# Own scan moved from VectorE to GpSimd, products taken by PSUM bank, and another order of TensorE's work in the mixer

## The chip, the cores and the metric

The kernel runs on all 8 cores of one Trainium2 chip in one launch. The time is device microseconds of the slowest core. The cores do not talk to each other: each owns 128 of the 1024 latent tokens and 16 of the 128 context tokens, and computes what it needs of the others itself. TensorE is PE in the profile (its weight loads PEld), VectorE is DVE, ScalarE is ACT, GpSimd is POOL, SyncE is SP. All data are fp32; each fp32 matmul stands in the trace as two MATMUL records.

## The reference

One layer of a diffusion backbone, for latents and context (D = 1024), cut to its lines:

```python
h = rmsnorm(x) * (1 + sc1) + sh1                   # six modulation vectors from c and ada_w (1024 x 6144)
z = h @ w_in                                       # 512 ssm, 256 pool, 512 conv columns
# S5: 32 groups of 16 channels, 64 complex states each, forward and backward
h_t = lam_bar * h_(t-1) + b_bar @ u_t              # both directions, latents start from cached states
y_ssm = gelu(C @ h + d * u); y_ssm *= sigmoid(y_ssm @ w_glu + b_glu)
y = concat(y_ssm, pool(u_pool), conv(u_conv)) @ w_out
x = x + g1 * y
x = x + g2 * ((silu(h2 @ w1) * (h2 @ w3)) @ w2)    # h2 is modulated rmsnorm(x), D_FF = 2816
return rmsnorm(x) * final_g, final context states
```

## The kernel before

**The states.** A core splits its 128 latents into 16 chunks of 8 tokens. `chunk_states(n)` (L707, matmul L719, n = 0 to 7) gives what each chunk adds to the states: 16 small matmuls of 32 columns. ACT copies them to `st` (`v_evac`). `scan` (L1479) then walks over 15 steps, each four operations on 128x128 elements with a wait between the dependent ones; it runs on DVE in four pieces, (1,4), (4,9), (9,12), (12,16), between other work of the loop below. `fins`, the final context states, is copied when it is done (L1605), and ACT copies the context states to `stf` after that.

**The other cores' tokens.** The states at the edges of the core's block come from the seven far blocks ("slots" i = 0 to 6). For each slot PE computes the projection `z_far(i)` (L628), `weigh(i)` (L649: 64 or 128 records, sixteen groups of columns in PSUM banks 2 and 3), DVE makes `products(i)` (L1461: two operations on 128x1024 elements over both banks), PE sums them in `gather(i)` (L662 to L666), ACT copies, PE turns (`gather_turn`, L673), ACT makes `Fe` (`end_sides`, L1048), and a chain step adds it to `F`: `F = F * hop + Fe`. Chain steps 0 to 3 (`LINK = 4`) run on GpSimd (L457 to L462), 4 to 6 on DVE (`far_step`, L1464). The PE loop L817 goes over i = 2 to 6 with `z_far(i)`, `gather(i-2)`, `weigh(i-1)` and work between: convolution means, `lag_kernels(n)` (L676; n = 3 in i = 5, before `gather(3)`), which need `output_weights` (L1410, DVE, two in each of the steps i = 2 to 4, two ahead of the loop), and two modulation chunks `ada` (L500, each four matmuls of 512 columns).

**Behind the lag kernels.** ACT writes each lag kernel to memory (`kb_out`, 64 when all four are written); GpSimd, after its chain step 3, loads them as `toep` in 16 loads (L471), and later adds positions to `xres` (L477).

**After the last slot.** DVE forms `edge` and the entering states `stf` (L1615 to L1630, `entered` 2 for the first half, 4 for the second). PE runs `outputs_of_inputs(m)` (L730) and `outputs_of_states(m)` (L742, 64 records of 64 columns for each m) for m = 0 to 3; ACT applies the gelu (`y_rows`), DVE turns it (`yT`); then the GLU (L885), the output projection `out_half` (L863) and the feed forward (L930, L945, L956).

**The weights** come as chunks of 1 MB through a ring (L322), issued by SP in a fixed order, each when its slot's last user is done. The 16 modulation chunks of the second set use two slots in turn, so chunk 6 can be loaded when chunk 4 has been used. After chunk 15 follow AT_GLU, AT_OUT (for out halves 0 and 1), two loads of `xres` (L373), and AT_OUT+1 (out halves 2 and 3), +2, +3 and the feed forward's.

All engines' orders are written out by hand; they meet by semaphores alone. The order of PE's work just before the loop is:

```python
        ada(ada2 + 4)
        ada(ada2 + 5)
        for c in range(8):
            chunk_states(c)
        far_squares(2)
        ada(ada2 + 6)
        ada(ada2 + 7)
```

Of the kernel before, what the change touches and what calls it, by code (L numbers as in the profile page):

```python
# [16 lines left out]
ALU = mybir.AluOpType  # L17

NCORES = 8
P = 128  # L20
D = 1024
KT = D // P
# [3 lines left out]
FAR = NCORES - 1  # L26
# [15 lines left out]
LINK = 4  # L42
# [14 lines left out]
SR = 2 * SD  # L57
# [84 lines left out]
def build(nc, A, O):  # L142
# [136 lines left out]
    def sem(name):  # L279
        if name not in sems:  # L280
            sems[name] = nc.alloc_semaphore(name)
        return sems[name]
# [110 lines left out]
    def _(pool):  # L393
# [56 lines left out]
                                    dview(z_dram, 16 * g0 * CH * CHW + s * CHW, [[CH * CHW, 16], [16 * CH * CHW, ng], [1, CHW]])).then_inc(sem(f"u8{half}_in"), 16)  # L450


        pool.wait_ge(sem("chain_ready"), 1)
        for i in range(LINK):
            f = lambda flip: view(F, Q if flip else 0, [[2 * Q, 2], [-Q if flip else Q, 2], [1, Q]])
            t0, t1 = (view(kc, K_INV + 4 * Q * e, [[2 * Q, 2], [Q, 2], [1, Q]]) for e in range(2))
            TT(t0, f(False), view(hop, i * Q, [[0, 2], [0, 2], [1, Q]]), ALU.mult).then_inc(sem("pool_step"), 1)  # L457
            n_pool[0] += 1
            step(TT(t1, f(True), view(hops, 2 * i * Q, [[0, 2], [Q, 2], [1, Q]]), ALU.mult))
            step(TT(F[:, :, :, :], t0, t1, ALU.add))  # L460
            pool.wait_ge(sem("e_sides"), 2 * i + 2)
            TT(F[:, 0, :, :], F[:, 0, :, :], Fe[i % 2][:, :, :], ALU.add).then_inc(sem("f_added"), 1)  # L462
            pool.wait_ge(sem("f_added"), i + 1)
# [30 lines left out]
    def _(pe):  # L494
# [136 lines left out]
        def weigh(i):  # L631

            both = i >= SAME
            if both:
                pe.wait_ge(sem("u_sides"), 2 * (i - SAME) + 2)
            else:
                pe.wait_ge(sem("u_made"), i + 1)
            if i == 0:
                pe.wait_ge(sem("wb_evac"), 16)
                pe.wait_ge(sem("window"), 3)  # L640
                pe.wait_ge(sem("sig"), 1)
                pe.wait_ge(sem("lam_evac"), 16)
            else:
                pe.wait_ge(sem("prods"), 2 * i)
            for pg in range(4):
                for t_ in range(2 if both else 1):
                    for j in range(4):
                        q = 4 * pg + j
                        last = mm(bv(2, 256 * pg, [[1, 256]], 32 * j, 32), uf[i % 2][t_][:, 32 * q:32 * q + 32], lam[:, t_, q, :, :], start=(t_ == 0), stop=(t_ == 1 or not both))  # L649
            last.then_inc(sem("p_done"), 1)  # L650

        def gather(i):
# [154 lines left out]
        z_far(1)  # L807
        weigh(0)
        pool_linear()
        ada(ada2 + 4)  # L810
        ada(ada2 + 5)
        for c in range(8):
            chunk_states(c)
        far_squares(2)
        ada(ada2 + 6)
        ada(ada2 + 7)
        for i in range(2, FAR):  # L817
            far_mean(i)
# [47 lines left out]

        pe.wait_ge(sem("mixed"), 4)
        pe.wait_ge(sem("ada_row"), 3)
        for m in range(3):
            out_half(m, range(4, KT))  # L870
        outputs_of_states(0)
        outputs_of_states(1)
        outputs_of_states(2)
        pe.wait_ge(sem("y_rows"), 2)
        outputs_of_inputs(3)
        outputs_of_states(3)
        pe.wait_ge(sem("y_rows"), 6)
        out_half(3, range(4, KT))
# [409 lines left out]
    def _(dve):  # L1288
# [164 lines left out]
        def products(i):  # L1453
# [6 lines left out]
            for r in range(2):  # L1460
                TT(view(prod[r], 0, [[256, 4], [P, 2], [1, P]]), bv(2, 0, [[256, 4], [P, 2], [1, P]]),  # L1461
                   view(brow[g % 2], r * 4 * P, [[P, 4], [0, 2], [1, P]]), ALU.mult).then_inc(sem("prods"), 1)

        def far_step(i):  # L1464

            if i == LINK:
# [6 lines left out]
            dve.wait_ge(sem("e_sides"), 2 * i + 2)  # L1473
            TT(F[:, 0, :, :], F[:, 0, :, :], Fe[i % 2][:, :, :], ALU.add).then_inc(sem("f_added"), 1)
            dve.wait_ge(sem("f_added"), i + 1)

        n_scan = [0]

        def scan(lo, hi):  # L1479

            for j in range(lo, hi):
                cur = lambda flip: view(st, (SR if flip else 0) + SPOS * j, [[-SR if flip else SR, 2], [SD + (BL - 2 * j) * SPOS, 2], [1, Q]])
                nxt = view(st, SPOS * (j + 1), [[SR, 2], [SD + (BL - 2 * j - 2) * SPOS, 2], [1, Q]])
                lr = view(lam8, 0, [[0, 2], [Q, 2], [1, Q]])
                li = view(lam8, 2 * Q, [[2 * Q, 2], [Q, 2], [1, Q]])
                h3, t3 = (view(t, 0, [[2 * Q, 2], [Q, 2], [1, Q]]) for t in (held, turn))
                step(TT(t3, li, cur(True), ALU.mult), TT(h3, lr, cur(False), ALU.mult))
                step(TT(t3, t3, nxt, ALU.add))
                step(TT(nxt, h3, t3, ALU.add))

        for n in (8, 16):
            powers(n, 0)
# [77 lines left out]
        for i in range(2, FAR):  # L1570
# [2 lines left out]
                modulation(1, 4)  # L1573
            if i < 5:
                output_weights(2 * i - 2)
            else:
                scan(*((1, 4), (9, 12))[i - 5])
            if i < 6 and i - 2 >= LINK:
                far_step(i - 2)
            products(i - 1)  # L1580
            if i == 4:
                dve.wait_ge(sem("ln_root"), 1)
                step(nc.vector.reciprocal(lnr[:, :], lnr[:, :]))
# [10 lines left out]
            if i == 3:  # L1594
                for d in range(2):
                    for r in range(2):
                        kept = view(step8, (4 * r + d) * BL * NPAIR, [[NPAIR, BL], [1, NPAIR]])
                        others = view(step8, ((2 + r) * BL + (BL - 1) * d) * NPAIR, [[-NPAIR if d else NPAIR, BL], [1, NPAIR]])
                        STT(kept, others, first_side(1 - d), kept, ALU.mult, ALU.add).then_inc(sem("steps"), 1)
            if i == 5:  # L1600
                scan(4, 9)
            if i == 6:
                far_step(i - 2)
                scan(12, BL)
        nc.vector.tensor_copy(view(fins, 0, [[Q, 2], [NPAIR, 2], [1, NPAIR]]), view(st, BL * SPOS + NPAIR, [[SR, 2], [SPOS, 2], [1, NPAIR]])).then_inc(sem("finals"), 2)  # L1605
        far_step(FAR - 2)
        products(FAR - 1)
        modulation(2, 4)
        STT(gsc[:, 1, :, :], modc[:, 32:40, :], 1.0, view(pv, V_N2, [[1, KT], [0, 2]]), ALU.add, ALU.mult).then_inc(sem("gsc"), 1)
        far_step(FAR - 1)  # L1610
# [267 lines left out]
```

## Time and profile before

| what | value |
|---|---|
| median of 3 runs | 402.05 us (401.67 to 403.1) |
| the profiled execution: its time | 401.23 us |
| its span, slowest core (6) | 399.7 us (other cores from 397.2) |
| PE busy | 350.8 us (88%), 3332 matmul records |
| PEld busy | 272.5 us (68%) |
| DVE busy | 219.9 us (55%), 471 instructions |
| ACT busy | 118.7 us (30%) |
| POOL busy | 60.3 us (15%), 98 instructions |
| DMA | 84.47 MB, 211 GB/s over the span |

Busy time says how much an engine worked; the idle time in brackets in a row, with what it waited for, says who was late. "issue" as a releaser is time in which the engine waited for nothing that the profile shows. In the views "x" is the number of instructions, and times are from the start of the span.

### The profile page before, as it was taken

What the parts mean: (1) busy time and instruction counts of PE and PEld (TensorE: products, weight loads), DVE (VectorE), ACT (ScalarE), POOL (GpSimd) and SP (SyncE); (2) the same over time, 40 slices, a digit from 0 to 9 for tenths busy, and PEclk for the clock granted to TensorE, in tenths of its full rate; (3) what the DMA queues carried; (4) which work ended last, traced back from release to release, by engine and by line L of the source; (5) the groups of instructions that cost most, each with busy time, mean ns of one, the idle gap of its engine ahead of it and who ended that gap; (6) DMA issues with size and microseconds to landing.
All of it is one profiled execution on the core that took longest, in us unless ns stands there. A gap on an engine that the chain in (4) does not pass through costs nothing.

```text
span 399.7 us, 8819 instructions; the slowest of 8 cores (397.2 to 399.7 us)
## 1 busy us (share of the span) xinstructions
PE 350.8 (88%) x3332; PEld 272.5 (68%) x3332; DVE 219.9 (55%) x471; ACT 118.7 (30%) x285; POOL 60.3 (15%) x98
## 2 busy tenths in 40 slices
PE   0474899999996999999977759999999999999994
PEld 0221798865555444465534549899999999999993
DVE  2889999999989877996677652324000000000015
ACT  3330734565713332543151314222000000000024
POOL 2200067451010021020900200620000000000000
PEclk9997799999998899999998878999999999999998
DMA  7999997248835526537799893897778888884001
GB/s 185 322 340 323 298 337 262 82 82 239 238 111 177 202 76 252 211 87 283 92 104 282 237 351 107 257 294 255 295 239 282 259 280 265 266 276 146 2 0 59
DMA packets 17080, 84.47 MB, mean 211 GB/s; under 512 B 3216, under 2 KB 5520, under 8 KB 8336
## 3 DMA queue, kind: packets, MB, share of 16 engines
q1 hardware_dynamic: 14608, 80.28, 61.9%
q0 software_dynamic: 1280, 2.62, 5.9%
q10 hardware_dynamic: 1152, 1.02, 0.8%
q8 instruction: 27, 0.44, 0.5%
q14 instruction: 13, 0.11, 0.1%
HBM read 82.28 MB, written 1.64 MB: 210 GB/s over the span
## 4 chain that ended last, share of the span: by engine, by line
PE 74%; DVE 11%; DMA 5%; issue 5%; ACT 3%; POOL 1%; DVEq 1%; SPq 0%; ACTq 0%; POOLq 0%
PE banks L945 18%; PE banks L956 10%; PE banks L628 9%; PE banks L930 4%; PE banks L586 4%; PE banks L863 4%; PE banks L598 4%; PE banks L511 3%; PE banks L649 3%; DMA ring<-in_weights 3%; DMA xW<-in_x 2%; PE banks L719 2%; PE banks L530 2%; PE banks L563 1%; DVE prod L1461 1%
## 5 line engine op out<-in xcount | busy, mean ns | idle before, releaser
L945 PE MATMUL banks<-h,ring 128*128 128x144 f32 x576 | 72.0, 286 | 0.0
L945 PEld LDWEIGHTS banks<-h,ring 128*128 128x128 f32 x576 | 71.2, 190 | 0.0
L1685 DVE TENSOR_TENSOR fT<-gs,banks 128x144 f32<-128x144 f32 x18 | 5.5, 304 | 99.2 <-ACT gs L1272 99.2
L628 PE MATMUL banks<-ring,xf 128*128 128x512 f32 x112 | 49.6, 596 | 0.0
L956 PE MATMUL banks<-fT,ring 128*128 128x144 f32 x320 | 40.8, 286 | 0.0
L956 PEld LDWEIGHTS banks<-fT,ring 128*128 128x128 f32 x320 | 39.9, 190 | 0.0
L628 PEld LDWEIGHTS banks<-ring,xf 128*128 128x128 f32 x112 | 20.7, 190 | 23.4 <-issue 23.4
L1272 ACT ACTIVATE gs<-banks 128x144 f32<-128x144 f32 x18 | 5.2, 291 | 99.6 <-PE banks L945 99.6
L511 PE MATMUL banks<-ring,condT 128*2 128x512 f32 x192 | 25.2, 634 | 6.6 <-DMA ring<-in_weights 6.6
L530 PE MATMUL banks<-sq,ones_d 128*128 128x336 f32 x16 | 7.8, 654 | 15.4 <-ACT sq L1128 15.4
L649 PE MATMUL banks<-lam,u 128*32 128x256 f32 x320 | 19.8, 397 | 0.0
L586 PE MATMUL banks<-xW,ring 128*128 128x208 f32 x96 | 19.0, 349 | 0.2 <-ACT xW L1136 0.2
L1437 DVE SCALAR_TENSOR_TENSOR cacc<-va,pv,cacc 128x176 f32<-128x176 f32 x60 | 19.1, 398 | 0.0
L1461 DVE TENSOR_TENSOR prod<-banks,brow 128x1024 f32<-128x1024 f32 x14 | 16.5, 1220 | 4.1 <-PE banks L649 2.2
L586 PEld LDWEIGHTS banks<-xW,ring 128*128 128x128 f32 x96 | 16.9, 195 | 1.2 <-issue 1.2
L511 PEld LDWEIGHTS banks<-ring,condT 128*2 128x2 f32 x192 | 4.3, 87 | 19.0 <-issue 18.7
L530 PEld LDWEIGHTS banks<-sq,ones_d 128*128 128x128 f32 x16 | 3.7, 269 | 19.0 <-issue 19.0
L930 PE MATMUL banks<-xg,ring 128*128 128x146 f32 x128 | 16.6, 288 | 0.0
L930 PEld LDWEIGHTS banks<-xg,ring 128*128 128x128 f32 x128 | 16.1, 189 | 0.5 <-issue 0.5
L649 PEld LDWEIGHTS banks<-lam,u 128*32 128x32 f32 x320 | 10.0, 114 | 8.4 <-issue 3.1
L598 PE MATMUL banks<-xW,ring 128*128 128x256 f32 x64 | 14.6, 381 | 0.0
L1040 ACT ACTIVATE kc<-banks 128x256 f32<-128x256 f32 x7 | 2.7, 383 | 38.8 <-PE banks L666 38.8
(257 smaller groups left out, 564.1 us busy)
## 6 DMA issues: line engine op xcount, KB each, us to landing
ring<-in_weights SPq DMA_DIRECT2D x67, 1024.0 KB, 7.4
xf<-in_x SPq DMA_DIRECT2D x7, 512.0 KB, 3.7
toep<-kb_dram POOLq DMA_DIRECT2D x16, 128.0 KB, 9.4
brow<-in_rows SPq DMA_DIRECT2D x3, 512.0 KB, 24.2
xW<-in_x SPq DMA_DIRECT2D x1, 1344.0 KB, 9.6
out_tokens<-res SPq DMA_DIRECT2D x2, 288.0 KB, 2.3
braw<-in_bc SPq DMA_DIRECT2D x1, 512.0 KB, 17.0
cc<-in_bc SPq DMA_DIRECT2D x1, 512.0 KB, 24.5
```

Of the source, the lines that this page charges most:

```text
L511: last = mm(B[7][32 * q:32 * q + 2, :], condT[:, k, :], ring[SLOT[i]][:, 512 * q:512 * q + 512], start=(k == 0), stop=(k == KT - 1))
L530: mm(B[6][:, 0:NEAR], ones_d[:, :], sq[k % 2][:, 0:NEAR], start=(k == 0), stop=(k == KT - 1)).then_inc(sem("summed"), 1)
L586: last = mm(B[t][:, 0:WIN], w_tile(i, 8 * (t % 2) + k), xW[:, k, 0:WIN], start=(k == 0), stop=(k == KT - 1))
L598: last = mm(B[m % 2][:, 0:2 * P], w_tile(i, 8 * (m % 2) + k), view(xW, k * NEAR + C_OWN, [[WIN - C_OWN, 2], [1, P]]), start=(k == 0), stop ...
L628: last = mm(B[i % 2][:, :], xf[i % 2][:, k, :], w_rows(k), start=(k == 0), stop=(k == KT - 1))
L649: last = mm(bv(2, 256 * pg, [[1, 256]], 32 * j, 32), uf[i % 2][t_][:, 32 * q:32 * q + 32], lam[:, t_, q, :, :], start=(t_ == 0), stop=(t_ ...
L863: last = mm(B[O_BANK[m]][:, c:c + TOK], w_tile(i, 8 * (m % 2) + k), rhs, start=(k == 4 and (m == 0 or m > 2)), stop=(k == 3), skip_group_c ...
L930: last = mm(B[f][:, RAW * e:RAW * e + RAW], w_tile(i, KT * e + k), xg[:, k, :], start=(k == 0), stop=(k == KT - 1))
L945: last = mm(B[f % 4][:, TOK * e:TOK * e + TOK], w_tile(i, KT * e + k), h2[:, k, :], start=(k == 0), stop=(k == KT - 1))
L956: last = mm(B[4 + m // 3][:, TOK * (m % 3):TOK * (m % 3) + TOK], w_tile(i, KT * e + m), fT[f % 4][:, :], start=(f == 0 and m % 3 == 0), st ...
L1437: tapped = STT(cacc[j][:, :], src, w, cacc[j][:, :], ALU.mult, ALU.add)
L1461: TT(view(prod[r], 0, [[256, 4], [P, 2], [1, P]]), bv(2, 0, [[256, 4], [P, 2], [1, P]]), view(brow[g % 2], r * 4 * P, [[P, 4], [0, 2], [1, ...
```

## The change

- GpSimd gets `scan`, with its temporaries in `kc` where its chain steps have theirs. It waits for `chain_ready` and for all eight `v_evac`, then runs (1,5), (5,9), (9,13), (13,16), one piece ahead of each of its chain steps 0 to 3, and sets `scanned` after the last. DVE's scan is gone; DVE waits for `scanned` before it copies `fins`.
- DVE's `products` for slots 5 and 6 become `products_in_halves`: two operations of 128x512 on bank 2 when the first half of `weigh` is done (`p_half`), then two on bank 3 (`p_done`). The last one now stands before `far_step(5)`.
- PE: modulation chunks 4, 5 and 6 stand after chunk states 1, 3 and 5; chunk 7 stays after `far_squares(2)`.
- PE: `out_half(2)` goes between the outputs of states 0 and 1, and `outputs_of_inputs(3)` ahead of the outputs of states 2.

```diff
+        def scan(lo, hi):                     # GpSimd
+            for j in range(lo, hi):
+                TT(t3, li, cur(True), ALU.mult).then_inc(sem("pool_step"), 1)
+                n_pool[0] += 1
+                step(TT(h3, lr, cur(False), ALU.mult))
+                step(TT(t3, t3, nxt, ALU.add))
+                step(TT(nxt, h3, t3, ALU.add))
         pool.wait_ge(sem("chain_ready"), 1)
+        pool.wait_ge(sem("v_evac"), 8)
         for i in range(LINK):
+            scan(*((1, 5), (5, 9), (9, 13), (13, BL))[i])
+            if i == LINK - 1:
+                pool.sem_inc(sem("scanned"), 1)
...
+                if pg == 1 and i >= 5:        # weigh
+                    last.then_inc(sem("p_half"), 1)
...
-        ada(ada2 + 4)
-        ada(ada2 + 5)
         for c in range(8):
             chunk_states(c)
+            if c in (1, 3, 5):
+                ada(ada2 + 4 + c // 2)
         far_squares(2)
-        ada(ada2 + 6)
         ada(ada2 + 7)
...
-        for m in range(3):
-            out_half(m, range(4, KT))
+        out_half(0, range(4, KT))
+        out_half(1, range(4, KT))
         outputs_of_states(0)
+        out_half(2, range(4, KT))
         outputs_of_states(1)
-        outputs_of_states(2)
         pe.wait_ge(sem("y_rows"), 2)
         outputs_of_inputs(3)
+        outputs_of_states(2)
         outputs_of_states(3)
...
+        def products_in_halves(i):            # DVE
+            g = GROUP_OF[i]
+            dve.wait_ge(sem(f"rows{g % 2}_in"), 32 if g == 2 else 16)
+            dve.wait_ge(sem("e_rows"), i)
+            for h in range(2):
+                dve.wait_ge(sem("p_done"), i + 1) if h else dve.wait_ge(sem("p_half"), i - 4)
+                for r in range(2):
+                    last = TT(view(prod[r], 512 * h, ...), bv(2 + h, 0, ...), view(brow[g % 2], ...), ALU.mult)
+                    if h:
+                        last.then_inc(sem("prods"), 1)
...
-            else:
-                scan(*((1, 4), (9, 12))[i - 5])
...
-            products(i - 1)
+            if i < 6:
+                products(i - 1)
+            else:
+                products_in_halves(i - 1)
...
-            if i == 5:
-                scan(4, 9)
             if i == 6:
                 far_step(i - 2)
-                scan(12, BL)
+        dve.wait_ge(sem("scanned"), 1)
         nc.vector.tensor_copy(fins ...)
+        products_in_halves(FAR - 1)
         far_step(FAR - 2)
-        products(FAR - 1)
```

## Rows read from the trace of the kernel before

**Rows 1.** The chain of waits: shares of the span by engine.

```profile
PE 74%; DVE 11%; DMA 5%; issue 5%; ACT 3%; POOL 1%; DVEq 1%; SPq 0%; ACTq 0%; POOLq 0%
```

**Rows 2.** Timeline, PE, 115 to 134 us: start, length, engine, line, operation, [idle before <-releaser].

```profile
115.18 1.90 PE L511 MATMUL banks<-ring,condT 128*2 128x512 f32 x16
117.01 7.50 PE L719 MATMUL banks<-u,wb 128*64 128x32 f32 x234
128.05 1.49 PE L719 MATMUL banks<-u,wb 128*64 128x32 f32 x22 [3.54 <-issue]
131.23 2.96 PE L511 MATMUL banks<-ring,condT 128*2 128x512 f32 x16
```

**Rows 3.** DMA: queue 8 from 125.8 to 127 us; the ring load issued from 116 to 117.

```profile
q8 instruction: 1, 0.02, 4.9%
ring<-in_weights SPq DMA_DIRECT2D x1, 1024.0 KB, 7.2
```

**Rows 4.** Timeline, POOL: one chain step and the toep loads.

```profile
158.56 0.46 POOL L457 TENSOR_TENSOR kc<-F,hop 128x128 f32<-128x128 f32 x1
158.97 0.97 POOL L459 TENSOR_TENSOR kc<-F,hops 128x128 f32<-128x128 f32 x1
160.09 0.79 POOL L460 TENSOR_TENSOR F<-kc 128x128 f32<-128x128 f32 x1
191.05 8.89 POOL L471 DMA_DIRECT2D toep<-kb_dram  x16 [0.68 <-POOL F L462]
```

**Rows 5.** Timeline, DVE: waits for z_far and output weights.

```profile
141.58 0.75 DVE L1451 SCALAR_TENSOR_TENSOR u<-banks,rt,zshift 128x512 f32<-128x512 f32 x1 [2.08 <-PE banks L628]
155.44 0.75 DVE L1451 SCALAR_TENSOR_TENSOR u<-banks,rt,zshift 128x512 f32<-128x512 f32 x1 [1.67 <-PE banks L628]
158.65 0.98 DVE L1424 TENSOR_TENSOR wc<-wc_tmp,wc 128x576 f32<-128x576 f32 x1 [0.46 <-DVE wc L1422]
159.55 1.01 DVE L1425 TENSOR_TENSOR wc<-wc,wc_tmp 128x576 f32<-128x576 f32 x1
181.93 0.75 DVE L1425 TENSOR_TENSOR wc<-wc,wc_tmp 128x576 f32<-128x576 f32 x1
```

**Rows 6.** Timeline, DVE: products(5), two scan steps' first operation, the last F add.

```profile
208.12 2.36 DVE L1461 TENSOR_TENSOR prod<-banks,brow 128x1024 f32<-128x1024 f32 x2 [0.31 <-DVE st L1489]
213.16 0.29 DVE L1487 TENSOR_TENSOR turn<-lam,st 128x128 f32<-128x128 f32 x1
214.56 0.29 DVE L1487 TENSOR_TENSOR turn<-lam,st 128x128 f32<-128x128 f32 x1
225.50 0.23 DVE L1474 TENSOR_TENSOR F<-F,Fe 128x64 f32<-128x64 f32 x1 [2.26 <-ACT Fe L1048]
```

**Rows 7.** Timeline, PE, 185 to 241 us.

```profile
185.90 0.65 PE L696 MATMUL banks<-wc,bblk 128*32 128x128 f32 x16
189.22 3.66 PE L649 MATMUL banks<-lam,u 128*32 128x256 f32 x64
206.04 1.90 PE L511 MATMUL banks<-ring,condT 128*2 128x512 f32 x16
210.73 0.64 PE L662 MATMUL banks<-prod,kc 128*32 128x256 f32 x8 [2.79 <-DVE prod L1461]
213.04 4.73 PE L649 MATMUL banks<-lam,u 128*32 128x256 f32 x64
221.70 0.76 PE L662 MATMUL banks<-prod,kc 128*32 128x256 f32 x8 [2.90 <-DVE prod L1461]
230.44 2.27 PE L742 MATMUL banks<-wc,stf 64*32 64x128 f32 x128 [1.59 <-DVE stf L1630]
237.19 1.08 PE L742 MATMUL banks<-wc,stf 64*32 64x128 f32 x22 [2.74 <-issue]
241.11 1.94 PE L863 MATMUL banks<-ymp,ring 128*128 128x144 f32 x8
```

**Rows 8.** DMA: the ring load issued from 216.6 to 217.6 us.

```profile
ring<-in_weights SPq DMA_DIRECT2D x1, 1024.0 KB, 10.1
```

More of the change, by code:

```diff
@@ L450, in _ @@
                                     dview(z_dram, 16 * g0 * CH * CHW + s * CHW, [[CH * CHW, 16], [16 * CH * CHW, ng], [1, CHW]])).then_inc(sem(f"u8{half}_in"), 16)
+        def scan(lo, hi):
+            for j in range(lo, hi):
+                cur = lambda flip: view(st, (SR if flip else 0) + SPOS * j, [[-SR if flip else SR, 2], [SD + (BL - 2 * j) * SPOS, 2], [1, Q]])
+                nxt = view(st, SPOS * (j + 1), [[SR, 2], [SD + (BL - 2 * j - 2) * SPOS, 2], [1, Q]])
+                lr = view(lam8, 0, [[0, 2], [Q, 2], [1, Q]])
+                li = view(lam8, 2 * Q, [[2 * Q, 2], [Q, 2], [1, Q]])
+                h3, t3 = (view(kc, K_INV + 4 * Q * e, [[2 * Q, 2], [Q, 2], [1, Q]]) for e in range(2))
+                TT(t3, li, cur(True), ALU.mult).then_inc(sem("pool_step"), 1)
[3 more added lines that the diff above has]
+                step(TT(nxt, h3, t3, ALU.add))
         pool.wait_ge(sem("chain_ready"), 1)
+        pool.wait_ge(sem("v_evac"), 8)
         for i in range(LINK):
+            scan(*((1, 5), (5, 9), (9, 13), (13, BL))[i])
+            if i == LINK - 1:
+                pool.sem_inc(sem("scanned"), 1)
             f = lambda flip: view(F, Q if flip else 0, [[2 * Q, 2], [-Q if flip else Q, 2], [1, Q]])
@@ L1462, in products @@
                    view(brow[g % 2], r * 4 * P, [[P, 4], [0, 2], [1, P]]), ALU.mult).then_inc(sem("prods"), 1)
+        def products_in_halves(i):
[5 more added lines that the diff above has]
+                for r in range(2):
+                    last = TT(view(prod[r], 512 * h, [[256, 2], [P, 2], [1, P]]), bv(2 + h, 0, [[256, 2], [P, 2], [1, P]]),
+                              view(brow[g % 2], (4 * r + 2 * h) * P, [[P, 2], [0, 2], [1, P]]), ALU.mult)
+                    if h:
+                        last.then_inc(sem("prods"), 1)
         def far_step(i):
@@ L1475, in far_step @@
             dve.wait_ge(sem("f_added"), i + 1)
[L1477 to L1489, printed above, removed]
         for n in (8, 16):
```

## The prediction

> **What bounds the kernel now.** I read the chain of waits first: TensorE (PE) holds 74% of it, VectorE (DVE) 11% [rows 1]. So the profile has to be read for the places where PE waits, and there are three. (1) In the chunk states PE runs 234 small matmuls, stands 3.54 us with "issue" as the releaser, and runs the last 22 [rows 2]. (2) From 206 us on DVE is late: the gather of slot 5 waits 2.79 us for products, the gather of slot 6 2.90 us [rows 7]. (3) In the outputs of states PE waits 1.59 us for DVE's stf and, 42 matmuls into group 2, 2.74 us for "issue" [rows 7]. After 2.8 us and more of idle PE runs at 1.2 GHz for a few us: the 64 matmuls of weigh(6) take 4.73 us against 3.66 in weigh(4), the two modulation chunks after the chunk states 2.96 against 1.90 us [rows 2, 7].
>
> All times below are of the profiled execution, 401.2 us (span 399.7); the median of the runs is 402.05, 0.8 above it.
>
> **Chunk states with modulation chunks between.** PE's work is the same: 256 small matmuls and four chunks, before 115.2 to 134.2. The stall is in the supply of instructions: the next block of the instruction queue q8 is carried after 125.8 and PE goes on at 128.05 [rows 2, 3]; ahead of it were two ring loads, issued when chunks 4 and 5 had been used (116 and 117). After, four chunk states and one chunk are through at about 120; the next block is asked for there as before, but PE now reaches the same instruction about 1.9 us later, and only one ring load is ahead. What is late next is the third chunk: its ring slot comes free when chunk 4 is used (118.0), the load takes 7.2 us [rows 3], so it is there at 125.2, where PE would be at 122.7. Then 0.9 for the chunk, 1.9 for two chunk states (128.0), evacuation 0.8, squares 0.5, last chunk 0.9: 130.2 against 134.2, so -4. Bounds: no gain, if the block is as late as now (PE then stalls some 3.5 us further on); -5.
>
> The Trainium skill ("Runtime: NRT & Kernel Launch", section Instruction fetch mechanics) says that crossing a 16 KiB block costs one DMA tail bump, "mostly hidden", since the sequencer dispatches slower than blocks arrive. By that rule these edits to PE's order would be worth nothing; the trace disagrees, with stalls of 3.54 and 2.74 us in [rows 2, 7], and I go by the trace.
>
> **The scan on GpSimd.** DVE loses 15 steps of 1.40 us [rows 6], 21 us between 186 and 217. GpSimd gains 60 operations of the form of its chain step (128x128). Three of those take 0.46, 0.97 and 0.79 us and last 2.3 us together [rows 4], so a scan step of four costs about 3.1 us. Bounds: 1.8 (four at 0.46) to 4.5 (four at 1.12, start to start). Fifteen make 46 us, with four chain steps of about 2.9 us 58 us, from 127.3 (the last chunk state evacuated, 3 earlier than now) to about 187. This work lies beside PE; its price is in two places.
>
> First, it slows DVE. Where GpSimd's second operation ran, DVE's weight products were 0.98 and 1.01 us long [rows 5], where their twin at 181.93 is 0.75 [rows 5]. So one GpSimd operation beside a DVE operation costs DVE 0.2 us; the bounds are 0 (beside a product from PSUM I take none) and 0.5 (0.25 plus the start that came 0.3 late). Such DVE work meets 45 of GpSimd's operations (one for each of the five instructions of the eight output_weights, five beside the last taps); eight of them are chain steps that are there now, 37 are new: +7.4 us on DVE up to 183. Against it stand DVE's waits for PE that go, 2.08 and 1.67 us [rows 5]. The last output weights end at 182.7 - 3.75 + 7.4 = 186.3. lag_kernels(3) needs them; before, PE ran it at 185.90 [rows 7], and with -4 it could at 181.9. So PE stands there 4.4 us, the -4 is gone, and the clock falls: +0.5 and about 1.5 us for the matmuls after it (weigh(6) lost 1.1 so), together +2.
>
> Second, GpSimd's queue. Behind the scan stand the last chain steps and the 16 toep loads, issued from 191.05 [rows 4] when kb_out is complete. kb_out follows lag_kernels(3), now 0.5 later, so a scan that ends by 189 costs nothing. toep and xres fill the DMA engines until the ring load behind them (AT_OUT+1) is issued at 216.7 and lands 10.1 us later, 226.8 [rows 8].
>
> **Products without the scan, bank by bank.** products(5) starts at 208.12 now, because scan(9,12) stands ahead of it; weigh(5) ended at 206.04 [rows 6, 7]. After, the first bank's two products are done by then, and the second bank's two take 1.35 (half of 2.36 [rows 6], plus 0.1 each for a start): ready at 207.6. PE is busy until 207.9 with chunks 14 and 15, so gather(5) goes from 210.73 to 207.95: -2.8. Its turn and side copies keep their 2.3 us; weigh(6) then runs 210.3 to 213.8 at full clock (4.73 becomes 3.6). The second bank's products end at 215.35 and PE has its two small fillers until 215.1: gather(6) at 215.45 instead of 221.70, -6.25. From there to the last Fe copy takes 2.8 instead of 3.7 us at full clock: DVE's last F add at 218.4 instead of 225.50 [rows 6], -7.1. far_step(5), now behind products(6), ends at 217.1, and the modulation and the first half of far_step(6) at 218.2, under that wait. With the +2 from above the F add is at 220.4: -5.1. Without the cover of chunks 14 and 15 the new products would cost nothing more, as they are ready first.
>
> **Outputs of states.** States 0 start 4.9 us after the F add [rows 6, 7]: 225.3 to 226.4. out_half(2) needs AT_OUT+1, there at 227.3 (0.5 later with toep): until 228.4. states 1, inputs 3 and 26 small matmuls of states 2: 230.6. The next instruction block is asked for about 0.8 us into states 0 and now came 6.0 us after that (231.2 to 237.2, [rows 7]): 232.1, so a stall of 1.5 instead of 2.74 us. The rest of states 2 and states 3 at the lower clock, 1.08 and 1.9: 235.1, against 241.11 now, when the last out half starts [rows 7]: -6.0. From there on the feed forward follows PE and its ring loads follow PE's use of them, so the 6 us stay: 401.2 - 6.0 = 395.2, on the median's scale 396.0.
>
> **The rivals.**
> (A) GpSimd costs DVE next to nothing (for it: an operation beside products of PSUM left them at 2.36; against it: both 1.0 us rows). Then lag_kernels(3) runs at 182, toep starts near 187.5 and AT_OUT+1 is there at 223.3. F add at 225.5 - 7.1 - 3.5 = 214.9, states 0 at 219.8, out_half(2) until 224.4, states 3 over at 229.5: -11.5, 389.7, 390.5 on the median's scale.
> (B) GpSimd itself is late: 0.97 us for each of 72 operations, 70 us from 127.3, ends at 197.5. toep starts 6.5 later; AT_OUT+1 lands at 233.3; one out half, states 1, inputs 3, states 2 and 3 (5 us) end at 238.5, with a part at the lower clock at 239.5: -1.6, 400.4.
> (C) Slower: DVE pays a full GpSimd operation for each of the 45 (37 new) that meet it, 0.46 to 0.5 us instead of 0.2. For it: the late start in [rows 5], 0.46 us of idle and 0.98 in one. The weights then end at 182.7 - 3.75 + 37 x 0.5 = 197.5, lag_kernels(3) 11.6 late, toep starts at 202.5 and AT_OUT+1 lands at 238.4; states 3 end at 244.5: +3.4, 405.4. It turns from gain to loss where an operation costs DVE more than about 0.4 us. The Trainium skill ("SBUF — State Buffer", section Who interferes with whom) says that a DVE instruction with two SBUF inputs and a GpSimd one that reads SBUF take the shared ports as an exclusive lock for a whole instruction, the other fully blocked. By that rule (C) would hold; the trace agrees in kind, since both grow, but in size the DVE rows grew by 0.23 and 0.26 us.
> (D) It does not do what it says: the DMA chain toep, xres, AT_OUT+1 is not passed, instructions are late anyway, and what is won before is waited away: 402.
>
> **How the numbers follow.** Forecast 0.50 (396.0, its own range 392.5 to 399), A 0.20, B 0.12, C 0.12, D 0.06. Half a per cent is 2.0 us, about what a measurement tells from no change: faster means below 400.0. Faster: forecast, A and half of B, 0.76; same: half of B and D, 0.12; slower: C, 0.12. The range reaches from a little below A, 389.5, to above B and D, 402.5; C is left out.
>
> **What would show it.** Chunk states: no "issue" wait of 3.5 us, the last chunk before z_far(2) over near 130. output_weights: many rows of 0.9 to 1.0 us, the last near 186, and PE idle ahead of L696 for n = 3. GpSimd: scan over near 187, toep from 191 to 192. Products: four rows of 128x512 each for slots 5 and 6, and gathers with under 0.5 us of idle. Outputs: a wait for the ring at out_half(2), last out half at 235. It is wrong if DVE rows beside the scan stay at 0.75 (A), if toep starts after 195 (B, C), or if the last out half starts past 239.

## The result, and the profile after

The changed kernel takes 405.9 us (median of 4 runs, 404.56 to 406.4), the kernel before 402.29 in the same comparison (401.67 to 403.1). The ratio is 1.0083, interval 1.0051 to 1.0115: 0.8% slower, where 396.0 was forecast. The profiled execution took 404.56 us, its slowest core, 0, spans 403.0 (the others 397.4 to 402.7). Some executions of the runs below had a lowered granted clock on whole dies, so all times and ratios leave these out, and e5 to e8, where most were of that kind, are read by stretches at the usual clock: e6 and e7 without cores 4 and 5, e6 up to 187 us alone.

First the chain of waits of the changed kernel, slowest core, to be laid beside [rows 1]:

```profile
PE 63%; DVE 17%; DMA 8%; issue 6%; POOL 3%; ACT 3%; DVEq 1%; SPq 0%; ACTq 0%; POOLq 0%
```

PE has lost 11 points of it, to DVE (11 to 17), DMA (5 to 8) and POOL (1 to 3). The timeline of PE, same core, in the stretches of [rows 2, 7] (start, length, engine, line, operation, idle before it and what ended it):

```profile
128.91 1.04 PE L529 MATMUL banks<-ring,condT 128*2 128x512 f32 x8 [0.73 <-DMA ring<-in_weights]
...
174.76 1.18 PE L716 MATMUL banks<-wc,bblk 128*32 128x128 f32 x13 [3.18 <-ACT kbp L1130]
...
187.44 0.64 PE L716 MATMUL banks<-wc,bblk 128*32 128x128 f32 x16 [0.40 <-DVE wc L1445]
...
209.44 0.64 PE L682 MATMUL banks<-prod,kc 128*32 128x256 f32 x8
...
211.50 3.66 PE L667 MATMUL banks<-lam,u 128*32 128x256 f32 x64
219.36 1.07 PE L750 MATMUL banks<-toep,u 128*32 128x128 f32 x16 [4.20 <-DMA toep<-kb_dram]
220.36 1.12 PE L541 MATMUL banks<-kc,arow 128*128 128x128 f32 x4
221.41 1.08 PE L682 MATMUL banks<-prod,kc 128*32 128x256 f32 x8
...
231.25 1.97 PE L762 MATMUL banks<-wc,stf 64*32 64x128 f32 x64 [4.29 <-DVE stf L1648]
233.16 2.29 PE L882 MATMUL banks<-ymp,ring 128*128 128x144 f32 x8
...
239.35 1.91 PE L762 MATMUL banks<-wc,stf 64*32 64x128 f32 x103 [1.17 <-issue]
241.19 1.25 PE L882 MATMUL banks<-ymp,ring 128*128 128x144 f32 x8
242.27 1.88 PE L905 MATMUL banks<-yT,ring 128*128 128x144 f32 x14
246.33 4.14 PE L905 MATMUL banks<-yT,ring 128*128 128x144 f32 x18 [2.18 <-issue]
```

Four waits of [rows 2, 7] are gone or smaller: 3.54 us for instructions in the chunk states, 2.79 and 2.90 for products, and 2.74 for instructions is 1.17. In their place stand four others: 3.18 us for ACT's copy `kbp` in the middle of the lag kernels; 4.20 for `toep`, the lag kernels loaded back from memory, which `outputs_of_inputs(0)` (L750) needs; 4.29 instead of 1.59 for `stf`; and 2.18 for instructions inside the GLU (L905). The wait for `toep` ended no stretch of PE before the change. Now it is there on all eight cores (4.2, 3.0, 4.6, 1.0, 4.8, 2.2, 2.2 and 1.6 us).

A table of milestones of all kernels follows, each the median over the 8 cores of one profiled execution, in us from the start of the span; an end is the start of the last instruction. "lag" is the start of `lag_kernels(3)`, "toep" the issue of its first load, "weigh" the end of `weigh(6)`, "gather" the start of `gather(6)`, "F" the start of DVE's last F add, "states" the start of the outputs of states 0, "end" the end of states 3, "GLU" its end. The time beside the span is the median of the timed runs, where there were any.

| kernel | z_far(2) | lag | toep | weigh | gather | F | states | end | GLU | span | time |
|---|---|---|---|---|---|---|---|---|---|---|---|
| before | 133.1 | 184.8 | 190.0 | 217.0 | 220.7 | 224.3 | 229.3 | 240.5 | 246.2 | 399.2 | 402.29 |
| changed | 130.3 | 187.4 | 193.3 | 214.9 | 220.4 | 223.9 | 230.7 | 240.1 | 248.2 | 401.1 | 405.9 |
| e1 scan alone | 134.3 | 187.9 | 193.7 | 216.8 | 221.2 | 224.2 | 231.0 | 241.8 | 248.7 | 401.7 | 405.15 |
| e2 early order alone | 130.0 | 181.6 | 188.2 | 213.8 | 217.7 | 220.9 | 226.4 | 237.4 | 243.5 | 396.6 | 399.66 |
| e3 late order alone | 132.7 | 184.3 | 189.9 | 217.1 | 220.4 | 223.3 | 228.3 | 238.8 | 244.7 | 397.7 | 401.85 |
| e4 halves alone | 132.9 | 184.7 | 189.9 | 217.0 | 219.4 | 223.0 | 228.6 | 239.9 | 246.2 | 399.2 | 402.08 |
| e9 changed, scan on DVE | 129.8 | 181.4 | 187.1 | 213.9 | 216.5 | 219.4 | 225.5 | 235.1 | 242.4 | 395.3 | 398.18 |
| e10 divided scan, toep wait moved | 130.2 | 181.8 | 188.0 | 212.0 | 214.0 | 217.4 | 224.1 | 233.4 | 241.1 | 394.0 | 396.87 |
| e11 e10 with the old end | 129.4 | 180.9 | 187.0 | 210.7 | 212.7 | 216.3 | 223.6 | 234.9 | 241.2 | 394.1 | 398.26 |
| e12 changed, two waits moved | 129.7 | 187.2 | 192.6 | 214.5 | 216.6 | 221.3 | 226.6 | 237.0 | 245.0 | 398.2 | 401.42 |

The row "changed" against "before" is the account of the loss. 2.8 us are won by z_far(2); at the lag kernels they have become 2.6 of loss. The end of `weigh(6)` is 2.1 ahead again, since `products(5)` no longer stand behind the scan. That is waited away for `toep` (gather –0.3). From the last F add to states 0 it takes 6.8 instead of 5.0 us, and in the outputs the new order gives 1.8 back (end –0.4). The GLU then goes from 3.9 to 6.8 us of its own, and 2.0 us of loss go into the feed forward.

The time is that of the slowest core, and it lost more than the median: 403.0 against 399.7. Core 6 before and core 0 after start the last out half at 241.11 [rows 7] and 241.19, so all that was won had been waited away by then; the matmuls behind the GLU start at 246.81 and 250.31, and from there to the end both take the same time (152.9 and 152.7 us). On the slowest core the 3.3 us of loss lie inside the GLU.

### The profile page after: what moved, and what is told of

Its sections match the earlier page's. It is cut to its first block, busy times and chain, and to the rows that moved or that the text cites. A ratio compares the mean times of both kernels' runs of the same rounds, so it can differ in the third digit from the quotient of the medians.

```text
span 403.0 us, 8828 instructions; the slowest of 8 cores (397.4 to 403.0 us)
## 1 busy us (share of the span) xinstructions
PE 353.0 (88%) x3332; PEld 273.5 (68%) x3332; DVE 212.2 (53%) x415; ACT 118.8 (29%) x285; POOL 102.7 (25%) x158
## 4 chain that ended last, share of the span: by engine, by line
PE 63%; DVE 17%; DMA 8%; issue 6%; POOL 3%; ACT 3%; DVEq 1%; SPq 0%; ACTq 0%; POOLq 0%
PE banks L965 18%; PE banks L976 10%; PE banks L646 5%; DMA toep<-kb_dram 4%; PE banks L950 4%; PE banks L604 4%; PE banks L882 4%; PE banks L616 3%; DMA xW<-in_x 2%; POOL toep L489 2%; PE banks L548 2%; PE banks L594 2%; PE banks L762 2%; PE banks L529 1%; PE banks L905 1%
## 5 line engine op out<-in xcount | busy, mean ns | idle before, releaser
L548 PE MATMUL banks<-sq,ones_d 128*128 128x336 f32 x16 | 8.1, 676 | 15.4 <-ACT sq L1148 15.4
L461 POOL TENSOR_TENSOR kc<-lam,st 128x128 f32<-128x128 f32 x15 | 11.0, 730 | 38.0 <-ACT st L1117 36.0
L667 PE MATMUL banks<-lam,u 128*32 128x256 f32 x320 | 18.7, 381 | 0.0
L1481 DVE TENSOR_TENSOR prod<-banks,brow 128x1024 f32<-128x1024 f32 x10 | 11.8, 1220 | 7.6 <-PE banks L667 6.3
## 6 DMA issues: line engine op xcount, KB each, us to landing
braw<-in_bc SPq DMA_DIRECT2D x1, 512.0 KB, 17.4
```

The source lines that it names most:

```text
L548: mm(B[6][:, 0:NEAR], ones_d[:, :], sq[k % 2][:, 0:NEAR], start=(k == 0), stop=(k == KT - 1)).then_inc(sem("summed"), 1)
```

## The experiments

### One part at a time

Four kernels, each the kernel before with one of the four parts.

**e1, the scan alone:** GpSimd's `scan` as in the change, DVE's taken out, the rest as before.

```diff
+        pool.wait_ge(sem("v_evac"), 8)
         for i in range(LINK):
+            scan(*((1, 5), (5, 9), (9, 13), (13, BL))[i])
```

> The kernel before with the scan on GpSimd and nothing else of the change. Theory (the loss of 3.6 us has four parts: DVE slowed beside GpSimd, toep landing late, the xres additions beside the last chain step, and the late order of PE's work, which moves the wait for instructions into the GLU): lag_kernels(3) starts near 187.4 us as in the changed kernel (184.8 before, medians of the cores), GpSimd's toep loads at 193, but the GLU takes 3.9 us again instead of 6.8; 403 to 404.5 us. Rival (the scan is the whole loss and the rest of the change is harmless or a gain): as slow as the changed kernel or slower, 405.5 to 408 us.

Measured: 405.15 us, ratio 1.0049 (1.0033 to 1.0065), so +2.5 on its chip's 402.69. The lag kernels came 3.1 late, and toep 3.7. PE's waits behind 160 us, slowest core (total, times, longest):

```profile
PE banks L881 <- DMA ring<-in_weights: 3.2, 1, 3.2
PE banks L760 <- issue: 3.1, 1, 3.1
PE banks L748 <- DMA toep<-kb_dram: 2.4, 1, 2.4
PE banks L714 <- DVE wc L1443: 1.3, 1, 1.3
```

The time lies above the 403 to 404.5 us expected and below the rival's 405.5, and the GLU takes 4.8 us. So this part alone costs more than it gives, and its price is seen three times: DVE's weights, toep, and the ring load that waits behind toep.

**e2, the early order alone:** chunks 4, 5, 6 behind chunk states 1, 3, 5.

```diff
             chunk_states(c)
+            if c in (1, 3, 5):
+                ada(ada2 + 4 + c // 2)
```

> The kernel before with modulation chunks 4, 5 and 6 between the chunk states and nothing else. Theory: z_far(2) starts 2.8 us earlier (130.3 instead of 133.1, median of the cores), DVE keeps up because it is not slowed, lag_kernels(3) starts at 182 instead of 184.8, and 2 to 2.8 us are left at the end: 399.3 to 400.3 us. Rival (what is won early is waited away later, at DVE's output weights or at the ring loads): within 1 us of before, 401.3 to 403.

Measured: 399.66 us, 0.9919 (0.9896 to 0.9942), –3.0. z_far(2) starts 3.1 early, and 2.7 of it is left at the end of the GLU. The forecast's first step was right, and most of its gain is kept when nothing slows DVE: lag kernels at 181.6, toep at 188.2. But even here PE arrives so early that it waits for toep on three cores (0.6, 1.4 and 1.0 us), the slowest among them.

**e3, the late order alone:** `out_half(2)` between states 0 and 1, `outputs_of_inputs(3)` ahead of states 2.

```diff
         outputs_of_states(0)
+        out_half(2, range(4, KT))
         outputs_of_states(1)
+        outputs_of_inputs(3)
         outputs_of_states(2)
```

> The kernel before with out_half(2) between the outputs of states 0 and 1 and outputs_of_inputs(3) ahead of the outputs of states 2, and nothing else. Theory: the wait for instructions in the outputs of states shrinks by 1.5 to 2.5 us and comes back in the GLU, which takes 6 to 7 us instead of 3.9; 402 to 404.5 us. Rival (as I forecast: the large matmuls cover the wait): GLU 3.9 us, 400 to 401.3.

Measured: 401.85 us, 0.9973 (0.9955 to 0.9992), –0.8. I had expected the GLU's loss to come from this order; it has stalls of 0 to 1.4 us there and none on the slowest core, whose block comes late in states 2 instead (3.31 us). The order moves the wait for instructions, and where it lands differs from core to core.

**e4, the halves alone:** products of slots 5 and 6 by bank, DVE's scan pieces where they were.

```diff
-            products(i - 1)
+            products(i - 1) if i < 6 else products_in_halves(i - 1)
```

> The kernel before with products 5 and 6 in halves, the last one ahead of far_step(5), and the scan still on DVE. Theory: slot 6's products start about 1.6 us earlier since far_step(5) no longer stands ahead, slot 5's still stand behind scan pieces; 400 to 401.3 us. Rival (two more instructions of 0.1 us each and nothing won): 402 to 402.8.

Measured: 402.08 us, 0.9982 (0.9958 to 1.0005): no difference that can be told. `gather(6)` comes 1.3 us earlier (219.4), and states 0 only 0.7. For slot 5 nothing is won, and DVE, slowest core, shows why: the first bank's products of slot 5 stand behind a scan step and begin when both banks are ready, all four in one row.

```profile
208.14 0.29 DVE L1504 TENSOR_TENSOR st<-held,turn 128x128 f32<-128x128 f32 x1
208.74 2.48 DVE L1474 TENSOR_TENSOR prod<-banks,brow 128x512 f32<-128x512 f32 x4 [0.31 <-DVE st L1504]
```

The sum of the four parts is +2.5 – 3.0 – 0.8 and about 0, that is –1.3; together they gave +3.6. Some 5 us are interaction, and the rest of the experiments look for it.

### What the scan does to DVE

The sizes first, rows of DVE and GpSimd in the changed kernel, core 0, 172 to 187 us, to be laid beside [rows 4, 5]:

```profile
173.31 1.01 DVE L1441 TENSOR_TENSOR wc<-pw,cmore 128x576 f32<-128x576 f32 x1
177.29 2.36 DVE L1481 TENSOR_TENSOR prod<-banks,brow 128x1024 f32<-128x1024 f32 x2 [0.31 <-DVE wc L1445]
185.97 1.01 DVE L1445 TENSOR_TENSOR wc<-wc,wc_tmp 128x576 f32<-128x576 f32 x1
179.01 0.46 POOL L461 TENSOR_TENSOR kc<-lam,st 128x128 f32<-128x128 f32 x1
181.77 0.91 POOL L463 TENSOR_TENSOR kc<-lam,st 128x128 f32<-128x128 f32 x1
182.82 0.74 POOL L464 TENSOR_TENSOR kc<-kc,st 128x128 f32<-128x128 f32 x1
```

Beside products, which read one operand from PSUM, neither side grows (2.36 as in [rows 6], GpSimd 0.46). Beside the weights, both inputs of which are in SBUF, DVE goes from 0.75 to between 0.82 and 1.01 and GpSimd from 0.46 to between 0.74 and 0.97. Over the 40 weight operations DVE's busy time grew from 31.1 to 37.1 us (the groups by line and shape of both kernels, summed).

**e5 and e9, the changed kernel with the scan back on DVE** in four pieces, halves and both orders kept (e9 is e5 again, timed).

```diff
-            scan(*((1, 5), (5, 9), (9, 13), (13, BL))[i])     # GpSimd
+                scan(*((1, 4), (9, 12))[i - 5])                # DVE, as before
```

> The changed kernel with the scan back on DVE: early order, products in halves and late order stay. Theory (the scan on GpSimd undoes the gain of the early order): lag_kernels(3) starts at 181.6 us (187.4 in the changed kernel), the gains of the parts alone add up (3.0 for the early order, 0.7 to 0.9 for the late order, nothing for the halves), 398 to 399.3 us. Rival (the late order and the halves lose beside the early order, because toep and the instructions are late): 401 to 404 us.

> The kernel of e5 timed again (early order, halves, late order, the whole scan on DVE), because the chip was disturbed in most executions of that call. Theory: lag_kernels(3) at 181, the GLU at 5 to 6 us, 397 to 398.5 us. Rival: 399.5 us or more, as the early order alone.

Measured: e5 397.0 us in its profile; e9 398.18 (397.29 to 398.8), 0.9884 (0.9861 to 0.9907). The same change without its GpSimd part is 4.6 us faster than the kernel before, where the changed one is 3.6 slower: some 8 us between the two. Lag kernels 181.4, toep 187.1.

**e6 and e7, traffic that nobody waits for.** Both are the early order alone (e2) with DVE's scan where it was, and give GpSimd 60 operations that feed nobody in the places of its scan. In e6 they read and write SBUF as the scan does, in e7 they are memsets of 256 elements, which only write.

```diff
+                TT(t3, li, some, ALU.mult); step(TT(h3, lr, some, ALU.mult))       # e6, 15 times
+                step(TT(t3, t3, some, ALU.add)); step(TT(h3, h3, t3, ALU.add))
+                    step(nc.gpsimd.memset(view(kc, K_INV, [[1, 8 * Q]]), 0.0))     # e7, 60 times
```

> The early order alone (399.7 us), and beside it on GpSimd 60 operations of the scan's form and places that read and write scratch and feed nobody; the scan stays on DVE. Theory (GpSimd slows DVE's operations with two inputs in SBUF by 0.2 to 0.3 us each): output weights of 0.9 to 1.0 us, lag_kernels(3) near 187.4 instead of 181.6, 404.5 to 406.5 us. Rival (what cost time in the changed kernel is what waits for the scan, not its traffic): lag_kernels(3) near 182, 399 to 401 us.

> As the run with 60 operations beside, but each is a memset of 256 elements, which reads nothing. Theory (the read side is what the two engines share): output weights stay at 0.75 us, lag_kernels(3) near 181.6, 399 to 400.5 us. Rival (any GpSimd operation slows DVE): weights of 0.9 us and more, lag_kernels(3) at 184 or later, over 402 us.

Measured, from the start of z_far(2) to the lag kernels: 57.3 to 58.5 us in e6 and 51.5 to 52.0 in e7 on six cores each, against 51.5 to 52.4 in e2 and 55.9 to 58.2 in the changed kernel. The six cores of e7 span 394.5 to 395.8 us, e2's eight 394.1 to 398.1; what e6 would have taken to the end is not known. e6, DVE, core 2:

```profile
149.84 1.01 DVE L1435 TENSOR_TENSOR wc<-pw,cmore 128x576 f32<-128x576 f32 x1
150.77 1.00 DVE L1436 TENSOR_TENSOR wc<-pw,cc 128x576 f32<-128x576 f32 x1
```

e7, DVE and GpSimd, core 2:

```profile
155.29 0.74 DVE L1429 TENSOR_TENSOR wc<-pw,cc 128x576 f32<-128x576 f32 x1
156.49 0.76 DVE L1431 TENSOR_TENSOR wc<-wc_tmp,wc 128x576 f32<-128x576 f32 x1 [0.46 <-DVE wc L1429]
157.16 0.75 DVE L1432 TENSOR_TENSOR wc<-wc,wc_tmp 128x576 f32<-128x576 f32 x1
161.09 0.75 DVE L1427 TENSOR_TENSOR wc_tmp<-pws,cc 128x576 f32<-128x576 f32 x1
162.43 1.01 DVE L1429 TENSOR_TENSOR wc<-pw,cc 128x576 f32<-128x576 f32 x1
154.87 6.76 POOL L457 MEMSET kc<- 128x256 f32 x16
161.78 1.05 POOL L465 TENSOR_TENSOR kc<-F,hop 128x128 f32<-128x128 f32 x1
```

Sixteen memsets beside these four of DVE's operations cost nothing; beside the chain step that follows one takes 1.01. So what delays DVE is GpSimd operations that read SBUF, whatever they compute and whoever waits for them: about 6 us at the lag kernels (e6 against e2). The Trainium skill ("SBUF — State Buffer", section Who interferes with whom) says that a DVE instruction with two SBUF inputs contends with a GpSimd instruction that reads SBUF and not with one that only writes, and that one with a single SBUF input does not contend. The rows agree with all three.

### Where the freed time was waited away

**e8, a divided scan:** DVE does steps 1 to 11, GpSimd 12 to 15 once it has issued toep, when DVE has few such operations left, and DVE's copy of `fins` moves to just ahead of the last chain step; the early order, the halves and the late order as in the change.

```diff
+            scan(12, BL)                       # GpSimd, behind the toep loads
...
+                scan(*((1, 5), (9, 12))[i - 5])  # DVE, and scan(5, 9)
```

> Early order, halves and late order; of the scan DVE runs (1,5), (5,9) and (9,12) where it waits for PE anyway, GpSimd runs (12,16) after it has issued the toep loads, and the final states are copied just before the last chain step. Theory: DVE is not slowed ahead of 187, products(6) start when weigh(6) is done, but toep holds PE at outputs_of_inputs(0); 2 to 3 us under the run with the whole scan on DVE, 396 to 398 us. Rival (GpSimd's four steps are late and hold the final states, or the gain is waited away at toep and AT_OUT+1): as slow as that run, 398.5 to 400.5 us.

Measured: 398.12 us in its profile. `weigh(6)` ends at 210.8, 3.1 ahead of e9, but `gather(6)` starts at 214.6, only 1.9 ahead: PE waits 1.2 to 3.9 us for toep on six of the eight cores, and the GLU takes 6.2. Freeing DVE was real, and most of it was waited away: the one time is no better than e9's 398.18.

**e10, e8 with PE's wait for toep behind gather(6)** and its turn.

```diff
+        mod_turn(2, 4)
+        gather(FAR - 1)
+        gather_turn(FAR - 1)
         pe.wait_ge(sem("toep_in"), ...)
         outputs_of_inputs(0)
-        mod_turn(2, 4)
-        gather(FAR - 1)
         outputs_of_inputs(1)
-        gather_turn(FAR - 1)
```

> The hybrid scan of e8 with PE's wait for toep moved: the transposes of the modulation row, gather(6) and its turn come first, then the wait and outputs_of_inputs 0 and 1. Theory (toep held gather(6) by 1.2 to 3.9 us in e8): gather(6) starts at 212 to 213 instead of 214.6, DVE's last F add near 215.3, states 0 follow it by 6.8, and part is waited away at AT_OUT+1 and in the GLU: 395 to 397 us. Rival (the loads set the end, not PE): no better than e8's profiled 398 us.

Measured: 396.87 us, 0.986 (0.9836 to 0.9883), the fastest of all, though its interval overlaps that of e9. PE, slowest core, shows what it waits for now:

```profile
215.17 0.64 PE L682 MATMUL banks<-prod,kc 128*32 128x256 f32 x8 [1.10 <-DVE prod L1492]
218.19 2.79 PE L750 MATMUL banks<-toep,u 128*32 128x128 f32 x48
...
225.84 1.21 PE L762 MATMUL banks<-wc,stf 64*32 64x128 f32 x64 [2.51 <-DVE stf L1668]
...
233.38 1.90 PE L762 MATMUL banks<-wc,stf 64*32 64x128 f32 x103 [2.81 <-issue]
...
240.08 2.47 PE L905 MATMUL banks<-yT,ring 128*128 128x144 f32 x18 [1.91 <-issue]
```

The gather comes at 214.0 in the median of the cores, 2.5 ahead of e9, but states 0 are 1.4 and the span 1.3 ahead. From F add to states 0 it takes 6.7 us: GpSimd's xres additions (221.11 to 223.58 on this core) still fall beside DVE's chain, where two of its 128x256 operations take 1.27 and 1.49 instead of 0.42.

**e11, e10 with the old order of the outputs.**

```diff
-        out_half(2, range(4, KT))              # between states 0 and 1
+            out_half(m, range(4, KT))          # m = 0 to 2, ahead of states 0
```

> As the run before, but with the outputs of states in the order of before (three out halves first). Theory (the late order moves the wait for instructions into the GLU and PE waits longer for DVE ahead of states 0): GLU 3.9 us, the wait in states 2 back at 3 to 4 us; within 1 us of the run before. Rival (the late order is worth the 0.9 us that it was worth alone): 0.9 us or more slower than the run before.

Measured: 398.26 us, 0.9886 (0.9866 to 0.9907), 1.4 slower than e10, with intervals that overlap. The slowest core waits in two places:

```profile
PE banks L762 <- issue: 4.4, 1, 4.4
PE banks L882 <- DMA ring<-in_weights: 4.2, 1, 4.2
```

So the late order seems worth 0.8 us alone and 1.4 beside the rest, both at the edge of what can be told. Without it states 3 end 1.5 later than in e10, but the GLU takes 4.4 us and not 6.4: what the late order wins in the states, the GLU takes back, and the median cores span alike (394.1 and 394.0); the difference is in the slowest ones, 396.9 and 395.1.

**e12, the changed kernel with two waits moved:** PE's wait for toep as in e10, and GpSimd's additions to `xres` behind the entering states.

```diff
+        pool.wait_ge(sem("entered"), 4)       # ahead of the xres additions
```

> The changed kernel with two things moved: PE's wait for toep behind gather(6) and its turn, and GpSimd's additions to xres behind the entered states. Theory (toep's landing and the additions beside the last chain step are each a part of the loss): gather(6) near 217.5 instead of 220.4, the F add to states 0 in 5 us instead of 6.8; 2 to 3.5 us faster than the changed kernel, 402 to 404 us. Rival (the loss is only the slowed DVE ahead of lag_kernels(3)): 405 to 406 us.

Measured: 401.42 us, 0.9964 (0.9944 to 0.9983), –1.4 where the changed kernel has +3.6: some 5 us faster than it, more than expected. The lag kernels are as late as there (187.2), `gather(6)` is 3.8 earlier, and F add to states 0 takes 5.3 instead of 6.8. The F add itself is only 2.6 earlier, as on six of the eight cores PE now stands 0.9 to 2.1 us for instructions in the middle of `gather(6)`. DVE's first operation of that chain (L1633 and L1634 are the same line of the two kernels), changed kernel, with what stood beside it on GpSimd, core 0:

```profile
225.52 1.07 DVE L1633 TENSOR_TENSOR held<-F,qc 128x64 f32<-128x64 f32 x1 [0.17 <-DVE F L1507]
224.22 1.05 POOL L495 TENSOR_TENSOR xres<-xres,kc 128x512 f32<-128x512 f32 x1 [22.17 <-DMA xres<-in_x]
225.23 1.28 POOL L497 TENSOR_TENSOR xres<-xres,kc 128x512 f32<-128x512 f32 x1
```

and e12, slowest core:

```profile
222.40 0.23 DVE L1634 TENSOR_TENSOR held<-F,qc 128x64 f32<-128x64 f32 x1 [0.17 <-DVE F L1508]
```

The two moves were made together; the stretches tell them apart (3.8 us lie ahead of the gather, 1.5 behind the F add), the times do not. e12 is still 3.2 us slower than e9. DVE's price for the scan parts them by 5.8 us at the lag kernels, but at `gather(6)` they are 0.1 apart: e12's DVE, free of the scan, has the products of slot 5 ready, for which e9's PE waits 2.9 us on all eight cores. What parts them at the end opens again behind that: 1.9 at the F add, 2.6 at the end of the GLU, 2.9 in the span.

## Why the prediction was wrong, point by point

The forecast had the last out half start at 235.1 and everything behind it follow, 395.2 us in the profile; it started at 241.19, past the 239 that the forecast had named as a sign of being wrong, and the profile took 404.56. On core 0 the 9.4 us come in four places, each described below: 4.0 at `gather(6)` (221.41 for 217.45, which is its 215.45 with the +2 added), 0.6 from there to the last F add, 1.4 from the F add to states 0, and 3.3 behind the last out half. The outputs between took what was forecast.

**Chunk states (–4): right, and somewhat too large.** The 3.54 us wait is gone, and the third and last chunks wait 0.46 and 0.73 us for the ring. The last chunk was over at 129.9 for 130.2 forecast, but the forecast started from core 6; in the median of the cores z_far(2) comes 2.8 earlier, and e2 alone brings 3.0.

**GpSimd and DVE (+0.2 an operation, lag kernels +2): right in size, partly by another way.** DVE's weights, its operations on `step` and those on `xf` grew by 7.1 us (31.1 to 37.1, 1.7 to 2.3 and 2.7 to 3.2) for 7.4 forecast, and the last weights were over at 186.98 for 186.3. The scan was over at 184.5 and the operations of GpSimd's last chain step at 187.3, for "about 187"; the forecast's terms add up to 185.4, and its 187 was met without them. A step took 3.7 us beside weights and 2.2 beside products, for 3.1. But the wait forecast ahead of n = 3 was only 0.40 us; 3.18 came earlier, in n = 2, where PE needed ACT's copy `kbp`, and ACT stood 5.05 us for DVE's u. The sum came out alike, since it is the same DVE delay. Rival C had this price too large, as it took the 0.46 us of idle in [rows 5] for the lock; the same 0.46 stands in e7 beside memsets.

**"A scan that ends by 189 costs nothing": the step that failed.** It priced what GpSimd's queue costs by one consumer, the ring load of AT_OUT+1, and put PE's own wait for toep at nothing without a reason: `outputs_of_inputs(0)` stands ahead of `gather(6)` and needs toep, and it is one of the two "small fillers" of the forecast. On core 6 before, toep's last issue was at 199.4 and its slowest load landed 15.9 us later, at 215.3; PE came at 217.59, so it had 2.3 us of slack. The forecast had toep 0.5 later and PE at 215.8 (213.8 and the +2), so it had used up all of the slack without saying so, and whatever came later than that was PE's to wait for. After, on the slowest core (durations of the issue, start of first and last, and the landing):

```profile
L489 POOL DMA_DIRECT2D toep<-kb_dram x16: 562/562/586, 193.2 to 201.5; - x16
DMA to landing us min/median/max: 3.7/9.4/17.7
```

201.5 + 17.7 is 219.2, and PE, there at 215.16, went on at 219.36: toep was issued 2.1 us later than before and its slowest load took 1.8 us longer to land. `gather(6)` ran at 221.41, 4.0 later than forecast, and this one wait is all of that. Behind it the granted clock was 0.52 from 219.3 to 222.2, which is the 1.2 GHz level, and the way from the gather to the last F add took 3.6 us for 2.95. That the slack was gone could be had from the rows; that the landing would be slower again could not. e10 and e12 show the reverse, the gather 3.8 us earlier in e12 for a wait put elsewhere.

**Products by bank (–2.8, and no wait at either gather): right.** `gather(5)` ran at 209.44 without idle; the products of slot 6 took 1.29 and 1.29 us and were over before toep. e4 shows that it holds only with the scan out of their way.

**F add to states 0, "4.9 us": failed.** 6.8 in the median of the cores, 6.3 on core 0. The xres additions follow loads that follow toep. Before they ran from 221.90 to 224.38 and were over when DVE's last F add began at 225.50 [rows 6]; now they run from 224.22 to 226.51, beside the chain behind it. e12 gives 1.5 back. The forecast had moved toep and not what hangs on it.

**Late order (stall 1.5 instead of 2.74, –6 kept to the end): half right.** 1.17 us in states 2, as said. But PE stood again for instructions inside the GLU, 2.18 us, and the matmuls behind it ran at about half the clock: 18 took 4.14 us, where in e10 18 took 2.47. The forecast had no term for this, and it is the 3.3 us behind the last out half. `out_half(2)`, for which the forecast took 1.1 us, ran 2.29 at 1.2 GHz. The windows of the two stretches, changed kernel, core 0 (us, then busy time of PE, PEld, DVE, ACT and POOL with counts, PEclk, DMA share, GB/s):

```profile
233.20:235.40 2.20, 2.20 (x16) 1.92 (x12) 1.70 (x6) 0.45 (x2) 0.00 (x0) 0.50 0.99 290
246.40:250.20 3.80, 3.80 (x18) 3.80 (x19) 0.40 (x1) 0.76 (x2) 0.00 (x0) 0.55 0.00 0
```

"From there on the feed forward follows PE" held for the feed forward, but the forecast let the GLU keep its length without a reason. The rule of the Trainium skill ("Runtime: NRT & Kernel Launch", section Instruction fetch mechanics) by which a block costs little had been set aside for the trace, and the trace disagrees with it again (2.18 us in the GLU).

**The rivals.** B, toep late, had the right queue and too small a price, as it followed the same ring load. C's 405.4 us is within 0.5 of the measured 405.9, and that is luck: it had lag_kernels(3) at 197.5 and toep at 202.5, and they came at 187.4 and 193.3. D comes nearest in mechanism, "won before is waited away", but it ended at no change. The result lies above the range, and the slower side was given 0.12 with one mechanism, although three costs (toep, xres, the instructions of the GLU) had no price at all.

**What stays open.** Why a block is late in one kernel in states 2 and in another in the GLU: e3 and the changed kernel have the same order of PE there, and the stall sits in different places (3.31 in states 2 against 1.17 and 2.18). No run changed the number of instructions or the ring loads ahead of a block, so that the cause is the DMA queues' load at that time was not tried. e12's two moves were not timed apart, so that toep and xres have their prices from stretches alone, and e10 with the xres additions behind the entering states, which its rows point to, was not run.

## What to carry to other kernels

Work moved onto another engine's queue moves everything behind it: list each load and each addition that the queue issues later, when the last byte lands, and the first instruction that needs it, and hold it against the time at which that consumer now comes. An idle engine is not free for elementwise work when its reads meet those of the busy one: here memsets beside weights cost nothing, the scan delayed the weights by about 6 us. A gain is worth what the next waits leave of it: measure the parts alone and together, for here parts of –3.0, –0.8, 0 and +2.5 made +3.6, and two waits moved (e12) made –1.4 of it. Where a wait has some slack, a forecast that brings its engine forward has to say what is left of it.

## What the runs showed of the hardware that I had not expected

- The contention comes from reading alone and is paid by both engines: a GpSimd operation that reads beside a DVE operation with two SBUF inputs takes 0.74 to 0.97 instead of 0.46 us, DVE's up to 1.01 instead of 0.75; a GpSimd operation that only writes costs nothing (0.75 beside 16 memsets). A short one can be held as well: 1.07 us for DVE's 128x64, 0.23 without.
- Sixteen loads of 128 KB issued by GpSimd over 8.3 us needed 3.7 to 17.7 us more to land. The slowest of them took 15.2 to 17.4 us on the cores of the kernel before and 15.4 to 18.7 in e9, though e9 issued them earlier (188.2 to 196.5 on its slowest core). The landing of such loads can't be had by shifting the old one with the issue; what sets it was not tried.
- The longest wait for instructions in the slowest core's outputs or GLU is 2.2 to 4.4 us in every kernel of the table, and it moved with the order of work: 2.74 in states 2 before; 1.17 there and 2.18 in the GLU after; 2.81 and 1.91 in e10.
